# A hybrid decoder step on one core: the residual is loaded later, over the merged heads, and one expert's weights take its place in the early loads

## The chip, the cores and the metric

The kernel runs on one core of one Trainium2 chip. The metric is the device time of one execution in microseconds (us), as a median over runs. All inputs and outputs are in HBM, in float32.

## What is computed

One layer for 512 prompt tokens and 8 sample tokens (T = 520 rows of 1024 channels) that share the weights:

```
h = rmsnorm(x, norm_mix);  proj = h @ w_in                  # 9 parts: gMLP, gated DeltaNet, memory attention, gates
x = x + (g_a*o_a + g_b*o_b + g_c*o_c) @ w_o                  # merge of the three branches, residual x added
t = rmsnorm(x, norm_ffn)
...router: top group of 4, top 2 of the 8 experts in it...
for each of 32 experts:  y += (silu(t @ w_gate) * (t @ w_up) * combine) @ w_down
x = x + y;  return rmsnorm(x, norm_final), ...caches
```

The change touches the residual `x` of the merge line, the sum of squares of `rmsnorm(x, norm_ffn)`, and the first loads of `w_up` and `w_down`.

## The kernel before

Everything is channel-major: 128 partitions, 8 slices (`KD`) of 128 channels, 520 tokens along the free dimension. Each engine has its own instruction stream, written by one Python loop over the same list `SCHEDULE`; an engine takes its instructions strictly in the order of that list, and semaphores tie the engines together. All plain DMAs are issued by one engine, SyncE (SP), also in list order; a wait of SP holds back every DMA behind it.

The program has three stretches. First 48 weight blocks of 1 MiB (`raw`, split into a high part `w_h` by ScalarE and a low part `w_l` by VectorE) are multiplied with the normed input, with the DeltaNet recurrence in between. Then come four blocks of `w_o`: the merged heads of the eight head slices are made in `mrg` (events `fin`), split into `mr_h` and `mr_l` (`late_lo`, semaphore `fin_lo`, one count for each slice), and multiplied; VectorE adds the residual, `x1 = psum + x_res` (line 2209). Between the `w_o` tiles TensorE has small work: `r_mm` k (router matmuls of slice k, line 1464; the first one needs `w_r`, the router weights, loaded by SP at line 849 and scaled by GpSimd at line 2058), `turn_x` n (a transpose of part n of `x1`, line 1488, which needs VectorE's `x_rest` of part n-1, line 2228, since the PSUM bank is the same), and `sd_outer` h (line 1454). `sd_decay` h is VectorE's scaling of the state of head h (line 2521), which is loaded by `load_state_again` (line 647). `f_prep` k is ScalarE's square of `x1` slice k (line 1853) and GpSimd's addition of it to slice 0 (line 2032). Last come the 32 experts in 16 pairs: weights of a pair are 12 MiB, in `e_gate`, `e_up` and two sets of `e_down` (`e_down[side][i]`, side 0 for pairs 0, 2, 4 ..., side 1 for pairs 1, 3, ...). `load_first` issues the loads that the first pair needs and `e_down` of the second; from `load_second` on each load waits until TensorE is done with the buffer (`gate_mm`, `up_mm`, `y_mm`, `half_mm`).

Memory is laid out by hand in regions. `x_res` lies in CQ before; `e_down[1][1]` (the down weights of expert 3) has its home in CQ too, so it can't load before `x_res` is done with. `mrg` and `x1` share region M, slice by slice.

Of the kernel before, what the change touches and what calls it, by code (L numbers as in the profile page):

```python
# [20 lines left out]
ALU = mybir.AluOpType  # L21
# [6 lines left out]
T = SEQ + NS  # L28
# [3 lines left out]
NH = 8  # L32
# [254 lines left out]
def build_step(nc, a, o):  # L287

    ctx = ExitStack()
    with ctx:  # L290
# [141 lines left out]
        x_res = place("x_res", [128, KD, T], "CQ")  # L432
# [119 lines left out]
        xres_loaded = sem("xres_loaded")  # L552
# [68 lines left out]
        def _(sp):  # L621
# [69 lines left out]
            def load_first():  # L691

                kh = KD // 2
                sp.wait_ge(tile_mm, 2 * (NBLK - 1))
                sp.dma_start(e_up[:, 1], pair("w_up", 1, 1)[:, 0]).then_inc(eu_loaded, 16)
                sp.dma_start(e_up[:, 0, kh:KD], pair("w_up", 0, 1)[:, 0, kh:KD]).then_inc(eu_loaded, 16)
                sp.wait_ge(tile_mm, 2 * NBLK)
                sp.dma_start(e_gate[:], pair("w_gate", 0, 2)).then_inc(eg_loaded, 16)
                sp.dma_start(e_up[:, 0, 0:kh], pair("w_up", 0, 1)[:, 0, 0:kh]).then_inc(eu_loaded, 16)
                mmed(sp, ("sd_outer", NH - 1))  # L700
                sp.dma_start(e_down[0][1][:], pair("w_down", 1, 1)[:, 0]).then_inc(ed_loaded[0], 16)
                sp.wait_ge(xp_turned, NPART)
                load_down(2, 1)
# [55 lines left out]
            for ev in SCHEDULE:  # L759
# [80 lines left out]
                elif e == "late_loads":  # L840
                    mmed(sp, ("tr", NCH - 1))
                    sp.dma_start(x_res[:], a["x_t"].rearrange("p (k n) -> p k n", k=KD))\
                        .then_inc(xres_loaded, 16)
                elif ev == ("au", NCH - 1):
                    freed(sp, ("ss", NCH - 1))
                    sp.dma_start(o["gdn_p"].rearrange("p (h n) -> p h n", h=NH), st[:]).then_inc(out_st, 16)
                elif e == "fin_end":
                    sp.wait_ge(out_st, 16)
# [51 lines left out]
        def _(pe):  # L900
# [357 lines left out]
            for ev in SCHEDULE:  # L1258
# [209 lines left out]
                elif e == "f_norm":  # L1468
                    for k in (0, KD - 1):
                        if k == 0:  # L1470
                            pe.wait_ge(f_summed, KD - 2)
                        else:
                            pe.wait_ge(sq_ready, 16 + KD)
                        for t in range(NT):
                            last = mm(pp[3][0:TT, 0, 192 + t:193 + t], x_res[:, k, t * TT:(t + 1) * TT],
# [78 lines left out]
        def _(act):  # L1554
# [107 lines left out]
            for ev in SCHEDULE:  # L1662
# [187 lines left out]
                elif e == "f_prep":  # L1850
                    k = ev[1]
                    act.wait_ge(x1_ready, k + 1)
                    fn(x_res[:, k, :], x1[:, k, :], ACT.Square).then_inc(sq_ready, 1)
# [55 lines left out]
        def _(pool):  # L1909
# [7 lines left out]
            for ev in SCHEDULE:  # L1917
# [109 lines left out]
                elif e == "f_prep" and 0 < ev[1] < KD - 1:  # L2027
# [4 lines left out]
                    tt(x_res[:, 0, :], x_res[:, 0, :], x_res[:, k, :], ALU.add).then_inc(f_summed, 1)  # L2032
# [87 lines left out]
        def _(dve):  # L2120
# [38 lines left out]
            def tile(j, part, parts):  # L2159
# [47 lines left out]
                elif what == "wo":  # L2207
                    dve.wait_ge(xres_loaded, 16)
# [576 lines left out]
```

## Time and profile before

| what | value |
|---|---|
| time, median of 3 runs | 1329.7 us (1328.22 to 1330.25) |
| span of the profiled execution | 1331.9 us |
| TensorE matmul busy | 1258.3 us, 94% |
| VectorE, ScalarE, GpSimd busy | 488.4, 424.4, 202.0 us |
| bytes moved by DMA | 317.92 MB, 239 GB/s mean |

The profiled execution's own time is its span; it lies 2.2 us above the median of the runs. Times in rows are microseconds from the start of that span. TensorE is nearly always busy, but the chain that ended last also holds 13.6% of waiting for one load, `e_up`, all of it in the expert stretch, where the DMA engines are busy for more than nine tenths.

### The profile page before, as it was taken

Reading aid. Unit: us, or ns where it says so; the run is one execution under the profiler, and the core shown is the slowest. Engines: PE = TensorE matmul, PEld = TensorE weight load, DVE = VectorE, ACT = ScalarE, POOL = GpSimd, SP = SyncE. Lnnn points to the kernel's source line nnn. Section 1 sums busy time; section 2 is a strip of 40 time slices with the busy share of each in tenths; the row PEclk is TensorE's granted clock in tenths of the full one; section 3 lists DMA queues with packets and bytes.
Section 4 is the critical chain, followed back from the end, with each engine's and each line's share of the span. In section 5 each row is a group of like instructions: output and inputs, shape, how many; then the busy total and the mean of one; then the engine's idle time right before and its main releaser. Section 6 shows DMA issues by size and latency. Waiting matters only on the chain.

```text
span 1331.9 us, 23584 instructions
## 1 busy us (share of the span) xinstructions
PE 1258.3 (94%) x10186; PEld 982.4 (74%) x10186; DVE 488.4 (37%) x830; ACT 424.4 (32%) x730; POOL 202.0 (15%) x263
## 2 busy tenths in 40 slices
PE   5999999999999999989999896999999999999997
PEld 4999998788999999879999896644444454444443
DVE  5342343433345656463444776311111111111113
ACT  5532225343243557354456553001000010110004
POOL 1360000000122211710111054001000000100003
PEclk9999999999999999999999998999999999999998
DMA  5235338533161233432113249999999999999996
GB/s 230 94 96 169 121 127 335 204 127 118 73 231 68 92 102 99 143 104 88 57 40 112 96 168 366 418 386 430 429 430 432 402 425 431 430 429 432 431 404 179
DMA packets 68234, 317.92 MB, mean 239 GB/s; under 512 B 30111, under 2 KB 38687, under 8 KB 45489
## 3 DMA queue, kind: packets, MB, share of 16 engines
q1 hardware_dynamic: 65849, 312.80, 60.1%
q0 software_dynamic: 2304, 3.94, 0.8%
q8 instruction: 63, 1.03, 0.3%
q14 instruction: 18, 0.15, 0.0%
HBM read 296.07 MB, written 25.10 MB: 241 GB/s over the span
## 4 chain that ended last, share of the span: by engine, by line
PE 32%; DMA 16%; DVE 4%; ACT 2%; issue 2%; POOL 0%; SPq 0%; DVEq 0%; POOLq 0%; ACTq 0%
PE pp L1170 15%; DMA e_up<-in_w_up 14%; PE pp L992 6%; PE pp L1159 4%; PE pp L1042 2%; DMA yt<-y_rows 2%; PE pp L1103 1%; PE pp L1087 1%; PE pp L1047 1%; PE pp L1102 0%; DVE inv_s L585 0%; DVE inv L592 0%; DVE s_ring L2521 0%; DVE s_ring L2527 0%; PE pp L1125 0%
## 5 line engine op out<-in xcount | busy, mean ns | idle before, releaser
L992 PE MATMUL pp<-ht_h,w_h 128*128 128x260 f32 x1248 | 261.1, 290 | 0.7 <-DVE w_l L2135 0.7
L992 PE MATMUL pp<-ht_h,w_l 128*128 128x260 f32 x1248 | 251.5, 283 | 0.0
L992 PE MATMUL pp<-ht_l,w_h 128*128 128x260 f32 x1248 | 251.3, 283 | 0.0
L992 PEld LDWEIGHTS pp<-ht_h,w_h 128*128 128x128 f32 x1248 | 192.6, 189 | 5.0 <-issue 3.6
L992 PEld LDWEIGHTS pp<-ht_l,w_h 128*128 128x128 f32 x1248 | 192.6, 189 | 0.0
L992 PEld LDWEIGHTS pp<-ht_h,w_l 128*128 128x128 f32 x1248 | 192.6, 189 | 0.0
L2135 DVE TENSOR_TENSOR w_l<-raw,w_h 128x2048 fp32r<-128x2048 f32 x52 | 122.6, 2358 | 100.8 <-ACT w_h L1568 100.8
L1170 PE MATMUL pp<-e_up,xt 128*64 128x512 f32 x512 | 113.1, 594 | 11.9 <-DMA e_up<-in_w_up 11.9
L1159 PE MATMUL pp<-sel,h2p 104*128 104x128 bf16 x1920 | 114.8, 221 | 2.6 <-DVE sel L2593 2.6
L1568 ACT ACTIVATE w_h<-raw 128x2048 fp32r<-128x2048 f32 x52 | 99.6, 1916 | 47.4 <-PE pp L992 43.4
L1170 PE MATMUL pp<-e_gate,xt 128*64 128x512 f32 x512 | 112.6, 592 | 1.4 <-DVE xt L2640 1.4
L1170 PE MATMUL pp<-e_down,act_t 128*64 128x512 f32 x512 | 113.4, 595 | 0.0
L1159 PEld LDWEIGHTS pp<-sel,h2p 104*128 104x128 bf16 x1920 | 111.2, 99 | 2.9 <-DVE sel L2593 2.7
L1170 PEld LDWEIGHTS pp<-e_up,xt 128*64 128x64 f32 x512 | 35.9, 137 | 86.4 <-issue 67.4
L1170 PEld LDWEIGHTS pp<-e_gate,xt 128*64 128x64 f32 x512 | 36.8, 137 | 74.0 <-issue 74.0
L2652 DVE SCALAR_TENSOR_TENSOR act_r<-pp,slot_r,sg 128x512 f32<-128x512 f32 x16 | 12.0, 751 | 203.0 <-PE pp L1170 203.0
L2201 DVE SCALAR_TENSOR_TENSOR cacc<-xpad,params,cacc 128x512 f32<-128x512 f32 x72 | 63.3, 880 | 58.4 <-ACT cacc L1625 56.7
L1170 PEld LDWEIGHTS pp<-e_down,act_t 128*64 128x64 f32 x512 | 35.3, 137 | 65.9 <-issue 64.4
L2079 POOL TENSOR_TENSOR fill<-fill 128x1 f32<-128x1 f32 x47 | 16.3, 353 | 420.4 <-DVE y_sb L2665 268.0
L1883 ACT ACTIVATE act_t<-pp 128x512 f32<-128x512 f32 x16 | 9.6, 598 | 190.0 <-PE pp L1216 190.0
L2640 DVE TENSOR_TENSOR xt<-pp,params 128x1024 f32<-128x1024 f32 x16 | 19.6, 1225 | 86.3 <-PE pp L1159 86.3
L2665 DVE TENSOR_SCALAR y_sb<-pp,slot_w 128x512 f32<-128x512 f32 x16 | 12.0, 751 | 95.4 <-PE pp L1170 95.4
(445 smaller groups left out, 1684.7 us busy)
## 6 DMA issues: line engine op xcount, KB each, us to landing
e_down<-in_w_down SPq DMA_DIRECT2D x30, 2048.0 KB, 21.8
e_gate<-in_w_gate SPq DMA_DIRECT2D x15, 4096.0 KB, 18.9
e_up<-in_w_up SPq DMA_DIRECT2D x14, 4096.0 KB, 21.8
raw<-in_w_blk SPq DMA_DIRECT2D x52, 1024.0 KB, 5.3
kv_ring<-in_cache_k SPq DMA_DIRECT2D x8, 1024.0 KB, 6.8
kv_ring<-in_cache_v SPq DMA_DIRECT2D x8, 1024.0 KB, 4.9
s_ring<-in_state_gdn SPq DMA_DIRECT2D x16, 512.0 KB, 5.1
e_up<-in_w_up SPq DMA_DIRECT2D x3, 2048.0 KB, 17.3
```

The source lines that it names most:

```text
L992: last = mm(dst, w_[:, k, cs], x_[:, k, ts], start=(k == 0 and q == 0), stop=(k == KD - 1 and q == 2))
L1042: last = mm(out[:, u, :], lhs(u), rhs(u), start=True, stop=True)
L1047: last = nc.tensor.transpose(out[:, u, :], src(u), const("ident"))
L1087: last = mm(out[:, u, 0:64].rearrange("p (a n) -> p a n", a=2), m_t[n % 2][:, h, :], t_lo[:, h, :].rearrange("p (a x n) -> p a x n", a=2, ...
L1103: last = mm(out[:, u, 64:128].rearrange("p (a n) -> p a n", a=2), x_mid[:, h, :], up[:, h, :].rearrange("p (a x n) -> p a x n", a=2, x=2)[ ...
L1159: last = mm(pp[0][:, k // 4, (k % 4) * 128:(k % 4 + 1) * 128], src[:, t, k * 128:(k + 1) * 128], sel[:, t, :, :], start=(i == 0), stop=(i ...
L1170: last = mm(out[rows], lhs[:, rows], w, start=start, stop=stop, skip_group_check=True)
L1568: fn(w_h[b % 2][:], raw[b % 3][:], ACT.Copy).then_inc(hi_ready, 1)
L2079: return tt(fill[:, 4 + i:5 + i], fill[:, 3:4], fill[:, 3:4], ALU.mult)
L2135: tt(w_l[b % 3][:], raw[b % 3][:], w_h[b % 2][:].bitcast(F32), ALU.subtract).then_inc(lo_ready, 1)
L2201: ins = stt(c_[:, 0:SEQ], x_[:, tap:tap + SEQ], param("w_conv", 4 * SLOT[t] + tap), c_[:, 0:SEQ], ALU.mult, ALU.add)
L2640: tt(xt[:].rearrange("p (a k) n -> p a k n", a=2), pp[0][:].rearrange("p a (k n) -> p a k n", n=128), param("norm_ffn").rearrange("p (a k ...
```

## The change

1. `x_res` moves from region CQ to region M, over `mrg`, and `x1` is now computed in place. A slice of `x_res` may be loaded only when the merged head slice under it has been split. The load is cut in two: slices 0 and 1 when `fin_lo` is 2, slices 2 to 7 when `fin_lo` is 8. Both DMAs stand in SP's stream ahead of what was there.
2. At the place where `x_res` was loaded, SP now loads `e_down[1][1]` (2 MiB); `load_first` ends with one `e_down` load of 2 MiB, not two.
3. The squares of `f_prep` go to one slot `f_one` of 520 words and are summed in `f_sum` (the old `rstd`); ScalarE's square of slice k waits for GpSimd's addition of slice k-1. Before, eight slices of `x_res` held them.
4. In `load_first`, the 1 MiB piece of `e_up` for expert 0 (upper four slices) is issued before the 2 MiB piece for expert 1, with a wait for one `w_o` block less.

```diff
-        x_res = place("x_res", [128, KD, T], "CQ")
+        x_res = place("x_res", [128, KD, T], "M")
+        f_sum, f_one = rstd, place("f_one", [128, T], "MKV", 3072)
...
+                sp.wait_ge(tile_mm, 2 * (NBLK - 2))
+                sp.dma_start(e_up[:, 0, kh:KD], pair("w_up", 0, 1)[:, 0, kh:KD]).then_inc(eu_loaded, 16)
                 sp.wait_ge(tile_mm, 2 * (NBLK - 1))
                 sp.dma_start(e_up[:, 1], pair("w_up", 1, 1)[:, 0]).then_inc(eu_loaded, 16)
-                sp.dma_start(e_up[:, 0, kh:KD], pair("w_up", 0, 1)[:, 0, kh:KD]).then_inc(eu_loaded, 16)
...
                 sp.wait_ge(xp_turned, NPART)
-                load_down(2, 1)
+                sp.dma_start(e_down[1][0][:], pair("w_down", 2, 1)[:, 0]).then_inc(ed_loaded[1], 16)
...
                 elif e == "late_loads":
                     mmed(sp, ("tr", NCH - 1))
-                    sp.dma_start(x_res[:], a["x_t"].rearrange("p (k n) -> p k n", k=KD))\
-                        .then_inc(xres_loaded, 16)
+                    sp.dma_start(e_down[1][1][:], pair("w_down", 3, 1)[:, 0]).then_inc(ed_loaded[1], 16)
...
+                elif ev == ("fin", 1):
+                    sp.wait_ge(fin_lo, 2)
+                    sp.dma_start(x_res[:, 0:2], xk[:, 0:2]).then_inc(xres_loaded[0], 16)
                 elif e == "fin_end":
+                    sp.wait_ge(fin_lo, NH)
+                    sp.dma_start(x_res[:, 2:KD], xk[:, 2:KD]).then_inc(xres_loaded[1], 16)
                     sp.wait_ge(out_st, 16)
                     sp.dma_start(w_r[:], a["w_router"].rearrange("p (k n) -> p k n", k=KD))\
...
-                            last = mm(pp[3][0:TT, 0, 192 + t:193 + t], x_res[:, k, t * TT:(t + 1) * TT],
+                            last = mm(pp[3][0:TT, 0, 192 + t:193 + t], square[:, t * TT:(t + 1) * TT],
...
                     act.wait_ge(x1_ready, k + 1)
-                    fn(x_res[:, k, :], x1[:, k, :], ACT.Square).then_inc(sq_ready, 1)
+                    if k > 1:
+                        act.wait_ge(f_summed, k - 1)
+                    fn((f_one if k else f_sum)[:], x1[:, k, :], ACT.Square).then_inc(sq_ready, 1)
...
-                    tt(x_res[:, 0, :], x_res[:, 0, :], x_res[:, k, :], ALU.add).then_inc(f_summed, 1)
+                    tt(f_sum[:], f_sum[:], f_one[:], ALU.add).then_inc(f_summed, 1)
...
-                    dve.wait_ge(xres_loaded, 16)
+                    dve.wait_ge(xres_loaded[t >= 2], 16)
```

SP's stream around the `fin` events, before the change: `x_res` is loaded whole, then come the stored state, two blocks of `w_o`, the router weights, four states and the last block.

```order
L842 DMA x_res_166<-in_x_t 128x4160
L846 DMA out_gdn_p<-st_171 128x1024
L625 DMA raw1_176<-in_w_blk 128x2048
L625 DMA raw2_177<-in_w_blk 128x2048
L849 DMA w_r_174<-in_w_router 128x288
L647 DMA s1_ring0_144<-in_state_gdn 128x1024
L647 DMA s1_ring1_145<-in_state_gdn 128x1024
L647 DMA s1_ring2_146<-in_state_gdn 128x1024
L647 DMA s1_ring3_147<-in_state_gdn 128x1024
L625 DMA raw0_175<-in_w_blk 128x2048
```

The same place with the change.

```order
L844 DMA e_down11_197<-in_w_down 128x4096
L847 DMA out_gdn_p<-st_172 128x1024
L626 DMA raw1_177<-in_w_blk 128x2048
L850 DMA x_res_166<-in_x_t 128x1040
L626 DMA raw2_178<-in_w_blk 128x2048
L853 DMA x_res_166<-in_x_t 128x3120
L855 DMA w_r_175<-in_w_router 128x288
L648 DMA s1_ring0_144<-in_state_gdn 128x1024
L648 DMA s1_ring1_145<-in_state_gdn 128x1024
L648 DMA s1_ring2_146<-in_state_gdn 128x1024
L648 DMA s1_ring3_147<-in_state_gdn 128x1024
L626 DMA raw0_176<-in_w_blk 128x2048
```

Two DMAs are new among them: 1040 words a partition ahead of block 50 (`raw2`), and 3120 words a partition ahead of the router weights, which themselves now stand behind the wait for `fin_lo` 8.

The end of SP's stream before the expert loop, before the change.

```order
L651 DMA out_gdn_s<-s1_ring2_146 128x1024
L695 DMA e_up_192<-in_w_up 128x4096
L696 DMA e_up_192<-in_w_up 128x2048
L698 DMA e_gate_191<-in_w_gate 128x2x4096
L699 DMA e_up_192<-in_w_up 128x2048
L701 DMA e_down01_194<-in_w_down 128x4096
L660 DMA e_down10_195<-in_w_down 128x4096
L660 DMA e_down11_196<-in_w_down 128x4096
```

The same with the change.

```order
L652 DMA out_gdn_s<-s1_ring2_146 128x1024
L696 DMA e_up_193<-in_w_up 128x2048
L698 DMA e_up_193<-in_w_up 128x4096
L700 DMA e_gate_192<-in_w_gate 128x2x4096
L701 DMA e_up_193<-in_w_up 128x2048
L703 DMA e_down01_195<-in_w_down 128x4096
L705 DMA e_down10_196<-in_w_down 128x4096
```

The two `e_up` pieces have changed places behind the same store of a state, and the second `e_down` load is gone from here. On TensorE, VectorE, ScalarE and GpSimd no instruction has moved; only operands and waits differ.

## Rows read from the trace of the kernel before

**Rows 1.** The page: DMA and bytes in 40 slices; the last chain by line.

```profile
DMA  5235338533161233432113249999999999999996
GB/s 230 94 96 169 121 127 335 204 127 118 73 231 68 92 102 99 143 104 88 57 40 112 96 168 366 418 386 430 429 430 432 402 425 431 430 429 432 431 404 179
...
PE pp L1170 15%; DMA e_up<-in_w_up 14%; PE pp L992 6%; PE pp L1159 4%; PE pp L1042 2%; DMA yt<-y_rows 2%; PE pp L1103 1%; PE pp L1087 1%; PE pp L1047 1%; PE pp L1102 0%; DVE inv_s L585 0%; DVE inv L592 0%; DVE s_ring L2521 0%; DVE s_ring L2527 0%; PE pp L1125 0%
```

**Rows 2.** What TensorE waited for: 840 to 920 us, then 920 to 1300 us.

```profile
PE pp L1170 <- DVE xt L2640: 1.4, 1, 1.4
...
PE pp L1170 <- DMA e_up<-in_w_up: 11.9, 8, 2.4
```

**Rows 3.** SP's timeline, 714 to 880 us: start, us, queue, line, DMA.

```profile
721.19 0.33 SPq L842 DMA_DIRECT2D x_res<-in_x_t  x1
...
749.57 0.43 SPq L849 DMA_DIRECT2D w_r<-in_w_router  x1
762.08 1.75 SPq L647 DMA_DIRECT2D s_ring<-in_state_gdn  x4
765.87 0.33 SPq L625 DMA_DIRECT2D raw<-in_w_blk  x1
...
813.67 0.46 SPq L695 DMA_DIRECT2D e_up<-in_w_up  x1
...
857.72 0.37 SPq L725 DMA_DIRECT2D e_up<-in_w_up  x1
872.11 0.82 SPq L660 DMA_DIRECT2D e_down<-in_w_down  x2
```

**Rows 4.** Stretches: busy time of PE, PEld, DVE, ACT, POOL; clock, DMA share, GB/s.

```profile
765.00:770.00 5.00, 4.43 (x40) 4.25 (x38) 3.55 (x5) 3.11 (x4) 2.38 (x2) 1.00 1.03 401
...
868.00:870.00 2.00, 2.00 (x12) 0.72 (x10) 0.00 (x0) 0.00 (x0) 0.00 (x0) 1.00 0.97 418
870.00:872.00 2.00, 2.00 (x12) 0.67 (x10) 0.00 (x0) 0.69 (x1) 0.00 (x0) 1.00 0.29 123
872.00:874.00 2.00, 2.00 (x12) 0.62 (x10) 1.59 (x3) 0.00 (x0) 0.83 (x2) 1.00 0.64 123
```

**Rows 5.** DMA issues of 745 to 752 us, then of 762 us: median us to landing.

```profile
raw<-in_w_blk SPq DMA_DIRECT2D x1, 1024.0 KB, 4.8
w_r<-in_w_router SPq DMA_DIRECT2D x1, 144.0 KB, 4.8
...
s_ring<-in_state_gdn SPq DMA_DIRECT2D x1, 512.0 KB, 3.6
```

**Rows 6.** Timeline of TensorE and GpSimd, 754 to 781 us.

```profile
769.37 1.02 PE L1464 MATMUL pp<-w_r,x 128*104 128x36 f32 x10
774.41 0.62 PE L1488 MATMUL pp<-consts,x 128*104 128x128 f32 x4
...
754.40 1.23 POOL L2058 TENSOR_TENSOR w_r<-w_r,params 128x288 f32<-128x288 f32 x1 [14.59 <-DMA w_r<-in_w_router]
769.13 1.89 POOL L2066 TENSOR_TENSOR u_diag<-u_st,consts 72x1024 fp32r<-72x1024 f32 x1
775.21 1.32 POOL L2032 TENSOR_TENSOR x_res<-x_res 128x520 f32<-128x520 f32 x1 [4.18 <-ACT x_res L1853]
```

**Rows 7.** Timeline of VectorE, 761 to 799 us.

```profile
761.97 1.49 DVE L2232 TENSOR_TENSOR mr_l<-mrg,mr_h 128x520 fp32r<-128x520 f32 x2
763.37 2.28 DVE L2135 TENSOR_TENSOR w_l<-raw,w_h 128x2048 fp32r<-128x2048 f32 x1
...
766.78 1.22 DVE L2521 TENSOR_TENSOR s_ring<-s_ring,s_bc 128x1024 f32<-128x1024 f32 x1
769.45 3.73 DVE L2135 TENSOR_TENSOR w_l<-raw,w_h 128x2048 fp32r<-128x2048 f32 x1 [1.45 <-ACT w_h L1568]
773.10 0.68 DVE L2228 TENSOR_TENSOR x_rest<-pp,h2p 104x512 f32<-104x512 f32 x1
773.75 0.70 DVE L2209 TENSOR_TENSOR x<-pp,x_res 128x520 f32<-128x520 f32 x1
```

**Rows 8.** ScalarE's squares, the third and the last of eight.

```profile
774.49 0.64 ACT L1853 ACTIVATE x_res<-x 128x520 f32<-128x520 f32 x1 [3.02 <-DVE x L2209]
...
817.43 0.64 ACT L1853 ACTIVATE x_res<-x 128x520 f32<-128x520 f32 x1 [3.01 <-DVE x L2209]
```

More of the change, by code:

```diff
@@ L551, in build_step @@
         sd_hi, sd_lo = sem("sd_hi"), sem("sd_lo")
-        xres_loaded = sem("xres_loaded")
+        xres_loaded = [sem(f"xres_loaded{i}") for i in range(2)]
         x1_ready = sem("x1_ready")
@@ L1473, in _ @@
                             pe.wait_ge(sq_ready, 16 + KD)
+                        square = f_one if k else f_sum
                         for t in range(NT):
-                            last = mm(pp[3][0:TT, 0, 192 + t:193 + t], x_res[:, k, t * TT:(t + 1) * TT],
+                            last = mm(pp[3][0:TT, 0, 192 + t:193 + t], square[:, t * TT:(t + 1) * TT],
                                       const("ones")[:, 0:1], start=False, stop=True, skip_group_check=True)
```

## The prediction

> **What bounds the kernel now.** I read the page first. In its 40 slices the DMA engines are at nine tenths from slice 25 on, at about 430 GB/s, and the chain that ended last holds 14% of waiting for `e_up` [rows 1]. So bytes taken out of the expert stretch look like money. The second view, TensorE's waits, says when: between 840 and 920 us it never waits for a DMA, only 1.4 us for `xt`; the waits for `e_up`, 11.9 us in 8 places, all come after 920 us [rows 2]. The third view, SP's timeline beside 2 us windows, says why these are two different matters. After `e_up` of pair 1, issued at 857.72, nothing is issued until 872.11, where SP has waited for TensorE to finish with the first down weights [rows 3]. The DMA engines are still full at 868 to 870, fall to a share of 0.29 in 870 to 872, and only recover within 872 to 874 [rows 4]. There is a hole: the queue has run dry and waits for TensorE. Whatever is loaded earlier than 870 us only widens it. Behind it every load is again tied to TensorE's progress, and that to the moment when expert pair 0 starts, 843 us. The kernel's end therefore follows the start of the experts, one to one; and that start follows the stretch from 765 to 843 us, in which TensorE works nearly without a gap and everything is chained to it.
>
> **The change part by part.** The sum is made against the profiled span, 1331.9 us, and is carried over to the median, 1329.7 us.
>
> *`e_down[1][1]` early.* 2 MiB leave the queue behind 821 us and are moved at 721 us instead, where `x_res`, 2.13 MB, was issued [rows 3]: the same load in the same quiet place, no cost there. At 430 GB/s [rows 1] the later queue is shorter by 2.10 / 0.430 = 4.9 us, and the hole at 870 us becomes 4.9 us longer. Cover: TensorE's own work up to 872 us. Worth 0. Were the hole not there, it would be worth up to 4.9 us; I keep that end for a rival.
>
> *The `e_up` pieces swapped.* The wait that is relaxed is not what holds SP: the first of these DMAs is issued at 813.67, right behind the store of the last states, which needs VectorE's last state update, and not before [rows 3]. 1 MiB goes 2 MiB sooner, behind the same instruction, and both are needed only at 850 us. Worth 0.
>
> *One sum, one slot.* The same eight squares and six additions. Square k now waits for addition k-1. Square 2 ran at 774.49 and the last at 817.43, some 8 us apart on average [rows 8], and an addition takes 1.32 us right behind its square [rows 6]. Worth 0. If GpSimd were late by more than 5 us it would cost ScalarE the difference.
>
> *`x_res` at `fin`.* Slices 0 and 1: SP waits for `fin_lo` 2 (about 752.5 us) with block 50 queued behind, which goes some 4 us later. ScalarE wants it only after 767 us, behind two finished `w_o` tiles; hidden. Slices 2 to 7: 1.60 MB, behind `fin_lo` 8. VectorE ends the last `mr_l` at 761.97 + 1.49 = 763.46 [rows 7]. Queued behind that DMA are now the router weights (before: issued at 749.57), the four states (before: 762.08) and block 51 [rows 3]. The data themselves are wanted at 773.75 [rows 7], and land well before. But who waits for the two next?
>
> (a) Router weights. Before, 1 MiB and 144 KB issued together, at 749.2 and 749.57, had landed 4.8 us after the second's issue [rows 5], so 5.2 us after the first's. Now 0.55 MB more stand ahead of the same 144 KB; at 401 GB/s [rows 4] that is 1.4 us: 763.46 + 5.2 + 1.4 = 770.05. GpSimd's scaling takes 1.23 us: 771.3. TensorE's first router matmuls stood at 769.37 [rows 6]. TensorE waits 1.9 us, with all its following tiles behind.
>
> (b) State 0. It landed 3.6 us after its issue with nothing ahead [rows 5], and VectorE used it at 766.78. Now it comes behind the router weights, by 0.52 / 0.401 = 1.3 us: 771.35. VectorE is in order: `sd_decay` 0 (1.22 us), then `w_l` of block 50 (2.28 us alone, 3.73 us where GpSimd's `u_diag` of 1.89 us ran beside it), then `x_rest` 0 (0.68) [rows 6, 7]. Alone they end at 775.55, against 773.78 before, 1.8 us later. But GpSimd, held back by the same router weights, now does an addition (1.32) and `u_diag` (1.89) from 771.3 to 774.5, just beside VectorE's two. From the 3.73 against 2.28, a GpSimd overlap of 1.57 us cost VectorE 1.45, nine tenths of it; 3.2 us of overlap would cost 2.9, and `x_rest` 0 would end at 778.45, 4.7 later. The second transpose on TensorE, 774.41 before [rows 6], needs `x_rest` 0, and had 0.6 us of slack over it. So TensorE's delay is the larger of 1.9 and (1.8 to 4.7) - 0.6, that is 1.9 to 4.0 us. I take 3.0, the middle: some of the overlap will be there, since both engines are released within 0.1 us of each other, but not every operation collides in full.
>
> Nothing later gives this back: the following stalls of this stretch (`x_rest` 3, the last slices, the router's chain of VectorE) hang on TensorE's own transposes. Sum: 0 + 0 + 0 + 3.0. The profiled span would be 1334.9, the median 1329.7 + 3.0 = 1332.7 us.
>
> Two rules of the Trainium skill bear on this. "DMA: Bandwidth & Descriptors", Queues, rings and completion order, says that each DMA engine takes a queue's descriptors in ring order; by that rule the small router load can't pass `x_res`, and the trace agrees (1 MiB and 144 KB together took 4.8 us [rows 5]). The same page, Anatomy of one DMA, gives 2.0 us plus bytes over 436 GB/s; 1.74 MB would then land 6.0 us after the issue, and term (a) would be an estimated 1.3 us instead of 1.9. "Perfetto Trace Analysis", Optimizing Scalar/DVE Operations, says GpSimd and VectorE share an SBUF read port; the 3.73 against 2.28 us [rows 7] agree.
>
> **The rivals.**
>
> *Faster: the 4.9 us come through.* This needs the hole at 870 us to be absent, or small, so that the queue behind 872 us starts with less in it, and pair 3 onward (where TensorE waits for `e_up` [rows 2]) sees its weights earlier. For it: the DMA engines are the fullest resource of the whole second half [rows 1]. Against it: the share of 0.29 [rows 4]. It decides as soon as the queue still holds more than 3.0 us of work at 872 us. Then 1329.7 + 3.0 - 4.9 = 1327.8 us. "Perfetto Trace Analysis", Identifying the Most-Contended Engine, would have one work on the engine with the highest use first, and promises this outcome. Chance 0.12.
>
> *Only the router weights are waited for.* State 0 lands earlier than I think (the DMAs overlap) or VectorE and GpSimd hardly collide. Then term (a) stands alone, 1.3 to 2.5 us, with 1.9 the value: 1331.6 us. For it: the slack of 0.6 us on `x_rest` 0 and VectorE's idle time of 1.45 us before `w_l` [rows 7]. Chance 0.28.
>
> *No effect.* `w_r` is landed by 768.1 in spite of the DMA ahead; then nobody is late: 1329.7 us. It would take a transfer of 1.6 MB in under 3 us, which no row shows. Chance 0.08.
>
> *The pile-up as forecast or worse*, 2.7 to 5 us: 1332.7 us. Chance 0.52.
>
> **How the numbers follow.** What a measurement of this kernel can tell from no change is about 0.2%, 2.7 us. The forecast case lies beyond it, on the slow side: slower 0.52. The two middle rivals lie within it: 0.36. The third counts as faster, 1.9 us under the median and by its upper end (no delay kept) 4.9: 0.12. The likeliest case alone has 1332.4 to 1333.7, since 4.0 is its bound. The range takes in the two middle ones and something for a slower collision: 1329.5 to 1334.8; it leaves out the faster case and little else.
>
> **What would show it right or wrong.** In the changed profile: the router weights are issued about 764 and land about 770; GpSimd's scaling ends about 771.3; TensorE has a new wait of 1.5 to 2.5 us ahead of the first router matmuls; `sd_decay` 0 waits about 4.5 us for its state; `w_l` of block 50 takes 3 to 4 us; the second transpose stands 2 to 4 us later than 774.41, and so does the first DMA of `load_first` (816 to 818 instead of 813.67) and the start of the gate matmuls (846 to 847.5). The hole at the second pair's down weights is then some 6 to 8 us long, with TensorE never waiting for a DMA before pair 3. I am wrong if the gate matmuls start within 1 us of where they did, or if they start late and the end doesn't follow, which would mean that the queue had mattered after all.

## The result and the profile after

| | time, median of runs | runs |
|---|---|---|
| with the change | 1335.28 us | 20, 1330.42 to 1340.02 |
| before | 1330.63 us | 20, 1327.14 to 1334.69 |

The ratio is 1.0033, with a 95% interval of 1.0024 to 1.0043: slower by 4.4 us, between 3.2 and 5.7. The measured time lies 0.5 us above the upper end of the predicted range. The run that was profiled took 1335.01 us with a span of 1332.7 us; 2.3 us lie around the span. If as much lay around the span of before, 1331.9, that profile shows an execution of 1334.2 us, an estimate, 3.6 above its median. So the spans, 0.8 us apart, say little. Places are therefore compared below by their distance from one anchor that lies ahead of all that changed work: the start of VectorE's last `mr_l` (761.97 before [rows 7], 759.96 after).

Two lines of the page answer to [rows 1]. TensorE is as busy (1258.7 against 1258.3 us). Counted from 0, slices 27 to 38 run at about 430 GB/s as before, but slices 25 and 26, where the experts start, fell from 418 and 386 to 374 and 363: over 33.3 us each that is 2.2 MB, about the 2 MiB that are loaded earlier now.

```profile
PE 1258.7 (94%) x10186; PEld 983.1 (74%) x10186; DVE 488.9 (37%) x830; ACT 424.2 (32%) x730; POOL 201.8 (15%) x263
...
GB/s 229 96 98 165 121 127 338 201 128 126 64 231 84 76 103 102 138 106 86 57 40 111 119 195 361 374 363 430 429 432 431 406 421 431 430 432 430 432 411 188
```

SP's timeline after, as in [rows 3]: the early 2 MiB of `e_down`, then the two pieces of `x_res` with the router weights and the states behind the second.

```profile
719.54 0.33 SPq L844 DMA_DIRECT2D e_down<-in_w_down  x1
...
750.90 0.33 SPq L850 DMA_DIRECT2D x_res<-in_x_t  x1
751.27 0.43 SPq L626 DMA_DIRECT2D raw<-in_w_blk  x1
761.48 0.33 SPq L853 DMA_DIRECT2D x_res<-in_x_t  x1
761.85 0.43 SPq L855 DMA_DIRECT2D w_r<-in_w_router  x1
762.33 2.56 SPq L648 DMA_DIRECT2D s_ring<-in_state_gdn  x4
...
815.47 0.46 SPq L696 DMA_DIRECT2D e_up<-in_w_up  x1
...
859.93 0.37 SPq L727 DMA_DIRECT2D e_up<-in_w_up  x1
874.32 0.82 SPq L661 DMA_DIRECT2D e_down<-in_w_down  x2
...
1291.37 2.46 SPq L891 DMA_DIRECT2D yt<-y_rows  x5
```

The router weights were issued at 749.57 before and are issued at 761.85 now, 14.3 us later by the anchor; they land 6.8 us after their issue, where it was 4.8 [rows 5]. VectorE's timeline after, as in [rows 7], shows who waits for the state behind them (in square brackets: idle time before, and what ended it):

```profile
759.96 1.49 DVE L2241 TENSOR_TENSOR mr_l<-mrg,mr_h 128x520 fp32r<-128x520 f32 x2
...
769.89 1.78 DVE L2530 TENSOR_TENSOR s_ring<-s_ring,s_bc 128x1024 f32<-128x1024 f32 x1 [5.02 <-DMA s_ring<-in_state_gdn]
771.70 3.87 DVE L2144 TENSOR_TENSOR w_l<-raw,w_h 128x2048 fp32r<-128x2048 f32 x1
775.50 0.68 DVE L2237 TENSOR_TENSOR x_rest<-pp,h2p 104x512 f32<-104x512 f32 x1
```

GpSimd beside it, as in [rows 6]: scaling, addition, `u_diag`, without a gap between them.

```profile
768.68 0.67 POOL L2067 TENSOR_TENSOR w_r<-w_r,params 128x288 f32<-128x288 f32 x1 [30.53 <-DMA w_r<-in_w_router]
769.30 1.28 POOL L2041 TENSOR_TENSOR rstd<-rstd,f_one 128x520 f32<-128x520 f32 x1
770.55 2.88 POOL L2075 TENSOR_TENSOR u_diag<-u_st,consts 72x1024 fp32r<-72x1024 f32 x1
```

And TensorE, as in [rows 6]: L1470 are the router matmuls, L1495 the transposes.

```profile
769.45 1.08 PE L1470 MATMUL pp<-w_r,x 128*104 128x36 f32 x10 [1.91 <-issue]
770.36 0.62 PE L1495 MATMUL pp<-consts,x 128*104 128x128 f32 x4
...
776.23 0.65 PE L1495 MATMUL pp<-consts,x 128*104 128x128 f32 x4 [1.51 <-DVE x_rest L2237]
...
845.57 4.94 PE L1176 MATMUL pp<-e_gate,xt 128*64 128x512 f32 x22 [1.40 <-DVE xt L2649]
```

The same matmuls and the load of `yt` (the output of the experts, read back at the end) in the kernel before:

```profile
843.36 7.09 PE L1170 MATMUL pp<-e_gate,xt 128*64 128x512 f32 x32 [1.40 <-DVE xt L2640]
...
1289.19 2.02 SPq L885 DMA_DIRECT2D yt<-y_rows  x5
```

The loss can be read off these rows. The first router matmuls stand 9.49 us behind the anchor, where they stood 7.40: 2.1 us. The second transpose stands 16.27 behind it, where it stood 12.44: 3.8 us. The first gate matmul of the experts stands 85.61 behind it, where it stood 81.39 (843.36): 4.2 us. Call this last distance D; it serves for every run below. From there on both kernels run in step: `yt` is loaded 445.80 us after the first gate matmul, 445.83 before. The stretch behind the load of `yt` took 41.3 us, 42.7 before; over the profiles of all fourteen kernels it lies anywhere between 39.2 and 43.8, and no run says why. That and the anchor, 2.0 us earlier than before, make 4.2 us into the 0.8 by which the spans differ.

The DMA queue of the expert stretch has two holes now, in windows as in [rows 4]:

```profile
846.00:848.00 2.00, 2.00 (x12) 0.74 (x10) 0.00 (x0) 0.00 (x0) 0.00 (x0) 1.00 0.70 279
848.00:850.00 2.00, 2.00 (x12) 0.69 (x10) 0.00 (x0) 0.00 (x0) 0.18 (x1) 1.00 0.03 8
850.00:852.00 2.00, 2.00 (x12) 0.65 (x10) 0.00 (x0) 0.00 (x0) 0.00 (x0) 1.00 0.84 262
...
870.00:872.00 2.00, 2.00 (x12) 0.60 (x10) 0.00 (x0) 0.00 (x0) 0.00 (x0) 1.00 0.58 246
872.00:874.00 2.00, 2.00 (x12) 0.69 (x10) 0.00 (x0) 0.69 (x1) 0.00 (x0) 1.00 0.00 0
874.00:876.00 2.00, 2.00 (x12) 0.72 (x10) 1.59 (x3) 0.00 (x0) 0.74 (x1) 1.00 0.63 123
```

Against 430 GB/s the last column lacks 3.4 us of transfer in the first three rows and 4.3 in the other three, 7.7 us together; the windows 870 to 874 of before lack 2.9 by the same count [rows 4]. So 2 MiB taken out of the queue (4.9 us) became 4.8 us of idle queue, and TensorE's waits for `e_up` remain nearly what they were, 11.7 us where 11.9 us stood, in 8 places as before [rows 2]:

```profile
PE pp L1176 <- DMA e_up<-in_w_up: 11.7, 8, 2.4
```

### The profile page after: what moved, and what is told of

It is laid out like the page before. It is cut to its first block, busy times and chain, and to the rows that moved or that the text cites. A ratio compares the mean times of both kernels' runs of the same rounds, so it can differ in the third digit from the quotient of the medians.

```text
span 1332.7 us, 23591 instructions
## 1 busy us (share of the span) xinstructions
PE 1258.7 (94%) x10186; PEld 983.1 (74%) x10186; DVE 488.9 (37%) x830; ACT 424.2 (32%) x730; POOL 201.8 (15%) x263
## 4 chain that ended last, share of the span: by engine, by line
PE 33%; DMA 16%; DVE 3%; ACT 3%; issue 2%; POOL 0%; SPq 0%; DVEq 0%; POOLq 0%; ACTq 0%
PE pp L1176 15%; DMA e_up<-in_w_up 14%; PE pp L998 6%; PE pp L1165 4%; PE pp L1048 2%; DMA yt<-y_rows 2%; PE pp L1109 1%; ACT qkv L1780 1%; DMA s_ring<-in_state_gdn 1%; PE pp L1093 1%; PE pp L1053 1%; PE pp L1108 0%; DVE s_ring L2530 0%; PE pp L1131 0%; PE pp L1121 0%
## 5 line engine op out<-in xcount | busy, mean ns | idle before, releaser
L1176 PE MATMUL pp<-e_up,xt 128*64 128x512 f32 x512 | 113.1, 594 | 11.7 <-DMA e_up<-in_w_up 11.7
```

Of the source, the lines that this page charges most:

```text
L1176: last = mm(out[rows], lhs[:, rows], w, start=start, stop=stop, skip_group_check=True)
```

## The experiments

Each of the twelve kernels was run beside the kernel before, 12 times (k5 and k12 6 times), and each ratio is to that kernel, with its 95% interval. "T2" is the distance in us from the anchor to the second transpose (before 12.44), D that to the first gate matmul (before 81.39); both come from one profile of each kernel.

| run | this, us | before, us | ratio | T2 | D |
|---|---|---|---|---|---|
| the change | 1335.28 | 1330.63 | 1.0033 (1.0024 to 1.0043) | 16.27 | 85.61 |
| k1, router weights first | 1332.72 | 1331.40 | 1.0015 (1.0000 to 1.0030) | 13.54 | 84.17 |
| k2, GpSimd's order | 1334.34 | 1331.40 | 1.0025 (1.0012 to 1.0039) | 14.64 | 82.79 |
| k3, router weights and state 0 first | 1331.53 | 1331.40 | 1.0004 (0.9991 to 1.0016) | 12.46 | 81.30 |
| k4, no early down weights | 1334.42 | 1331.40 | 1.0028 (1.0011 to 1.0044) | 15.89 | 86.15 |
| k5, 4 MiB copied | 1336.45 | 1330.55 | 1.0050 (1.0035 to 1.0064) | 15.99 | 84.44 |
| k6, before with half release | 1329.78 | 1330.55 | 0.9993 (0.9981 to 1.0005) | 12.44 | 80.66 |
| k7, k3 with half release | 1328.94 | 1330.55 | 0.9986 (0.9973 to 0.9999) | 12.46 | 81.31 |
| k8, k3, no early down weights | 1332.22 | 1330.55 | 1.0014 (0.9999 to 1.0028) | 12.46 | 81.31 |
| k9, before with late `x_res` | 1334.78 | 1331.64 | 1.0022 (1.0007 to 1.0037) | 15.96 | 84.41 |
| k10, k3 with quarter release | 1328.66 | 1331.64 | 0.9980 (0.9965 to 0.9995) | 12.46 | 81.43 |
| k12, router weights last | 1341.09 | 1331.64 | 1.0065 (1.0041 to 1.0090) | 21.42 | 91.86 |
| k13, k7, no early down weights | 1329.63 | 1330.15 | 1.0000 (0.9986 to 1.0015) | 12.46 | 81.28 |

From T2 to D every kernel does the same work, and yet it took between 68.2 us (k2, k6) and 70.6 us (k1): TensorE's granted clock falls to its lower level somewhere in this stretch and rises again, sooner in some profiles than in others. So D can be off by more than a microsecond, and T2 is the better measure of the stall.

My theory after the result: the loss is the place of the second `x_res` DMA in SP's queue, in two parts, the router weights (a) and state 0 (b), the second enlarged by GpSimd working beside VectorE; the early down weights are worth nothing while the queue has a hole. The rivals: only the router weights count; or the loss lies in something else (the sum of squares, the swap, the early load), or in bandwidth.

### Which of the things behind `x_res` is waited for: k1, k3, k2

k1 takes the router weights out from behind the late DMA:

```diff
                 elif e == "fin_end":
-                    sp.wait_ge(fin_lo, NH)
-                    sp.dma_start(x_res[:, 2:KD], xk[:, 2:KD]).then_inc(xres_loaded[1], 16)
                     sp.wait_ge(out_st, 16)
                     sp.dma_start(w_r[:], ...).then_inc(small_loaded, 16)
+                    sp.wait_ge(fin_lo, NH)
+                    sp.dma_start(x_res[:, 2:KD], xk[:, 2:KD]).then_inc(xres_loaded[1], 16)
```

> The changed kernel, with the router weights issued ahead of the wait for fin_lo 8, as before the change; x_res slices 2 to 7 still stand ahead of the four states. Measure: D, from the start of the last mr_l to the first gate matmul, 81.4 us before and 85.6 with the change. Theory (queue position: two waits, router weights and state 0): the wait ahead of the first router matmuls, 1.9 us, is gone; state 0 still lands 8 us after the last mr_l, but GpSimd's addition and u_diag are long over, so w_l takes 2.3 and not 3.9 us; TensorE's delay is 1.5 us, D about 82.9, time about 1.5 us over before. Rival (the in-place x1 or the single slot for squares costs the time): D stays at 85.6.

VectorE and TensorE in k1:

```profile
769.11 1.23 DVE L2530 TENSOR_TENSOR s_ring<-s_ring,s_bc 128x1024 f32<-128x1024 f32 x1 [4.42 <-DMA s_ring<-in_state_gdn]
770.37 2.29 DVE L2144 TENSOR_TENSOR w_l<-raw,w_h 128x2048 fp32r<-128x2048 f32 x1
...
767.16 1.02 PE L1470 MATMUL pp<-w_r,x 128*104 128x36 f32 x10
...
773.32 0.64 PE L1495 MATMUL pp<-consts,x 128*104 128x128 f32 x4 [0.95 <-DVE x_rest L2237]
```

TensorE's router wait is gone, and so is the collision: `w_l` takes 2.29 us, less even than the 3.73 of before, since GpSimd, no longer held back, did its part earlier. The state is still waited for, and 1.1 us are left at the second transpose. D is 2.8 above before, more than was expected; the other 1.7 us are mostly the clock, which in this profile was at the lower level already for the ten matmuls of `f_one` (1.87 us, and 1.05 with the change). The ratio fell from 1.0033 to 1.0015; the intervals overlap.

k3 puts state 0 ahead of the large piece too:

```diff
                     sp.dma_start(w_r[:], ...).then_inc(small_loaded, 16)
+                    load_state_again(0)
+                    sp.wait_ge(fin_lo, NH)
+                    sp.dma_start(x_res[:, 2:KD], xk[:, 2:KD]).then_inc(xres_loaded[1], 16)
-                    for h in range(4):
+                    for h in range(1, 4):
```

> The changed kernel, with the router weights ahead of the wait for fin_lo 8 and state 0 ahead of x_res slices 2 to 7; states 1 to 3 behind them. All else of the change stays: x_res over the merged heads, x1 in place, one slot for squares, expert 3's down weights early. Theory: both waits are gone, x_res lands some 7.5 us after the last mr_l and is wanted after 11.8; D back at 81.4, time within 0.5 us of before, since the early down weights give nothing. Rival 1 (other parts cost): D stays above 83. Rival 2 (the early down weights are worth something once the stall is gone): time 2 to 5 us under before.

```profile
764.86 1.22 DVE L2531 TENSOR_TENSOR s_ring<-s_ring,s_bc 128x1024 f32<-128x1024 f32 x1
767.53 3.72 DVE L2145 TENSOR_TENSOR w_l<-raw,w_h 128x2048 fp32r<-128x2048 f32 x1 [1.45 <-ACT w_h L1576]
...
772.50 0.62 PE L1496 MATMUL pp<-consts,x 128*104 128x128 f32 x4
```

These are the rows of before again, nearly the same `w_l` (3.72 us, 3.73 before) and the same 1.45 us of idle time ahead of it [rows 7]; T2 and D are back to within 0.1 us, and the ratio is 1.0004, 0.5 us over before (-1.2 to 2.1). Its interval lies wholly below that of the change. So the cost of the change is in the order of SP's queue: everything else of the change is still in k3.

k2 leaves the queue alone and moves only GpSimd's scaling of the router weights behind `f_prep` 0 and 1, `sd_decay` 0 and `sd_diag` 1 in the list.

```diff
-    out += [("sd_diag", 0), ("w_r_gain",), ("f_prep", 0), ("f_prep", 1), ("sd_decay", 0), ("sd_diag", 1)]
+    out += [("sd_diag", 0), ("f_prep", 0), ("f_prep", 1), ("sd_decay", 0), ("sd_diag", 1), ("w_r_gain",)]
```

> The changed kernel, with GpSimd's scaling of the router weights moved behind its first addition and u_diag 1, so that these run before the router weights land and don't share the moment with VectorE's sd_decay 0 and w_l. Theory: w_l falls from 3.9 to 2.3 us and sd_decay 0 from 1.8 to 1.2; the second transpose is no longer late for x_rest 0; the router wait of 1.9 us stays. D about 83.7, time about 2.1 us over before. Rival (the collision of GpSimd and VectorE is hidden behind the router wait): D stays at 85.6.

```profile
771.12 1.23 DVE L2530 TENSOR_TENSOR s_ring<-s_ring,s_bc 128x1024 f32<-128x1024 f32 x1 [4.86 <-DMA s_ring<-in_state_gdn]
772.38 2.29 DVE L2144 TENSOR_TENSOR w_l<-raw,w_h 128x2048 fp32r<-128x2048 f32 x1
...
770.89 1.08 PE L1470 MATMUL pp<-w_r,x 128*104 128x36 f32 x10 [2.00 <-issue]
```

Both waits for DMAs are still there, 2.00 and 4.86 us, but now `sd_decay` takes 1.23 and `w_l` 2.29 us, against 1.78 and 3.87 with the change. T2 falls by 1.6 us, to 2.2 above before, where the router wait alone holds it; that is what the collision costs at T2, in one profile. D is shorter than T2 would have it, because TensorE's clock in the stretch of the router and the gathers was higher in this profile (0.56 and 0.76 against 0.50 and 0.68). By the runs the collision is not shown: 1.0025 against 1.0033 is 1.1 us, and the intervals overlap.

### The queue's place alone, and more of it: k9, k12

k9 is the kernel before with one edit: `x_res` stays in its old region, and only its slices 2 to 7 are loaded at `fin_end`, as the change does.

```diff
                 elif e == "late_loads":
-                    sp.dma_start(x_res[:], ...).then_inc(xres_loaded, 16)
+                    sp.dma_start(x_res[:, 0:2], xk[:, 0:2]).then_inc(xres_loaded, 16)
...
                 elif e == "fin_end":
+                    sp.wait_ge(fin_lo, NH)
+                    sp.dma_start(x_res[:, 2:KD], xk[:, 2:KD]).then_inc(xres_rest, 16)
```

> The kernel before the change, with x_res still in its old region, but slices 2 to 7 loaded where the change loads them: behind the wait for fin_lo 8, ahead of the router weights and the states. Squares, x1, expert 3's down weights as before the change. Theory (the place in the queue alone costs the time): router wait of 1.6 to 2.1 us, second transpose 3.5 to 3.9 us later than the 12.4 us behind the last mr_l, D 85 to 86, time 3.5 to 4.5 us over before, ratio near 1.003. Rival (the overlaid region, the in-place sum or the single slot carry part of it): less than 2.5 us over before.

```profile
767.67 1.80 DVE L2523 TENSOR_TENSOR s_ring<-s_ring,s_bc 128x1024 f32<-128x1024 f32 x1 [4.68 <-DMA s_ring<-in_state_gdn]
769.50 3.87 DVE L2137 TENSOR_TENSOR w_l<-raw,w_h 128x2048 fp32r<-128x2048 f32 x1
...
767.25 1.25 PE L1466 MATMUL pp<-w_r,x 128*104 128x36 f32 x10 [1.59 <-issue]
```

The stall stands there whole, with the 1.80 and the 3.87 us of the change; T2 is 3.5 above before, D 3.0. Neither region M, nor the sum in one slot, nor the early load is needed for it. The time, 2.9 us over before (0.9 to 4.9), is less than the 3.5 to 4.5 that were expected; that the rest of the change adds up to a microsecond is not excluded by this run.

k12 is the change with the router weights behind the four states as well, another 2 MiB.

```diff
-                    sp.dma_start(w_r[:], ...).then_inc(small_loaded, 16)
                     for h in range(4):
                         load_state_again(h)
+                    sp.dma_start(w_r[:], ...).then_inc(small_loaded, 16)
```

> The changed kernel with the router weights moved behind the four states as well, so that 2.1 MB more stand ahead of them. Theory (transfers of this queue are served in order, and TensorE waits for the router weights): the wait ahead of the first router matmuls grows by 2.1 MB / 0.41 = 5.1 us, from 1.9 to about 7 us; state 0 lands 0.4 us sooner; the second transpose is 7 to 7.5 us late and D about 89, time about 7 us over before. Rival (small transfers slip past large ones): the wait stays near 2 us, time as the changed kernel.

```profile
774.09 1.92 PE L1470 MATMUL pp<-w_r,x 128*104 128x36 f32 x10 [6.62 <-issue]
775.81 1.07 PE L1495 MATMUL pp<-consts,x 128*104 128x128 f32 x4
```

The weights land 9.1 us after their issue, and TensorE waits 6.62. But the matmuls behind the wait are slow too: the ten take 1.92 us, not 1.02. The windows show why; the clock is the third column from the end.

```profile
772.00:774.00 2.00, 0.00 (x0) 0.00 (x0) 0.69 (x1) 0.00 (x0) 0.69 (x2) 0.50 1.08 440
774.00:776.00 2.00, 1.92 (x11) 1.95 (x12) 0.00 (x0) 0.00 (x0) 2.00 (x2) 0.50 0.44 184
776.00:778.00 2.00, 2.00 (x12) 1.99 (x11) 0.45 (x1) 0.60 (x1) 1.07 (x1) 0.50 0.01 4
```

TensorE's granted clock fell to its lower level, 1.2 GHz, during the wait, and stayed there until past 778 us. From the first router matmul to the second transpose TensorE needed 7.22 us, where it needed 5.04 before: the low clock adds 2.2 us to the 6.8 by which the router matmuls are late. T2 is 9.0 above before, where 7 to 7.5 were expected. D is 91.86, 10.5 above before; the ratio of 1.0065, 8.6 us, is smaller, with an interval of 5.5 to 12, and the profiled execution, 1345.33 us, was the slowest of the six.

### The early load and the holes: k4, k8, k5

k4 is the change without the early `e_down[1][1]`; `load_first` loads both again. k8 is the same edit made on k3, without the stall.

```diff
-                sp.dma_start(e_down[1][0][:], pair("w_down", 2, 1)[:, 0]).then_inc(ed_loaded[1], 16)
+                load_down(2, 1)
...
-                    sp.dma_start(e_down[1][1][:], pair("w_down", 3, 1)[:, 0]).then_inc(ed_loaded[1], 16)
```

> The changed kernel without the early load: expert 3's down weights load at the end of the first loads again, nothing takes their early place. Theory (the queue runs dry twice before pair 2's down weights, 3.3 us near 848 and 4.3 us near 873, so that 4.9 us of transfers fit in): time as with the change, within 0.5 us, D 85.6, the idle stretches of the DMA engines before 876 us shrink by 4.9 us. Rival (the earlier 2 MiB did shorten the expert stretch and hid part of a larger stall): time 3 to 5 us over the changed kernel.

```profile
850.00:852.00 2.00, 2.00 (x12) 0.62 (x10) 0.00 (x0) 0.00 (x0) 0.00 (x0) 1.00 1.00 418
...
872.00:874.00 2.00, 2.00 (x12) 0.61 (x10) 0.00 (x0) 0.69 (x1) 0.00 (x0) 1.00 0.44 188
874.00:876.00 2.00, 2.00 (x12) 0.72 (x10) 1.32 (x3) 0.00 (x0) 0.42 (x1) 1.00 0.45 90
```

The hole near 848 us is filled, one at 872 to 876 stays (2.7 us by the count in bytes, as in the kernel before), and the time is not to be told from that of the change (1.0028, intervals overlapping).

> As the run with both first, but without the early load of expert 3's down weights: x_res over the merged heads, x1 in place and one slot for squares alone. Theory: time as before and as with both first, within 0.5 us; D 81.4. Rival (the early load is worth its 4.9 us where no stall hides it): 2 to 5 us slower than the run with both first.

1.0014 against k3's 1.0004. The difference, some 1.3 us, is less than half the width of either interval; the profile of k8 has one load, that of pair 5's `e_up`, at 131.9 us behind the first gate matmul, where before has it at 129.9. That the early load is worth a little is possible, and not shown. k8 itself stands 1.9 us over before (-0.1 to 3.7), with T2 and D as before; whether the new place of `x_res` or the one slot costs something that the early load gives back in k3 stays open.

k5 goes the other way: the change with 4 MiB more in the queue behind the first loads, copied from HBM to HBM and used by nobody.

```diff
+                for i in range(2):
+                    sp.dma_start(copy_to[i], a["w_down"][8 + i]).then_inc(copied, 16)
```

> The changed kernel with 4 MiB more for the DMA engines: behind the last of the first loads two copies of 2 MiB each from HBM to HBM, which nobody waits for until the end. At the rate of loads, 430 GB/s, they take 9.8 us; the two idle stretches together are 7.6 us. Theory: D unchanged at 85.6; about 2.2 us of work spills over the second idle stretch and TensorE's waits for e_up from pair 3 on grow by that, time about 2 us over the changed kernel (more if a copy within HBM costs the engines more than a load of its size). Rival (transfers before 876 us are never on the path, whatever their size): no change. Second rival (they always are): 9.8 us over the changed kernel.

```profile
856.00:858.00 2.00, 2.00 (x19) 0.62 (x16) 0.12 (x1) 0.00 (x0) 0.00 (x0) 1.00 0.65 229
...
870.00:872.00 2.00, 2.00 (x12) 0.60 (x10) 0.00 (x0) 0.69 (x1) 0.00 (x0) 1.00 1.03 442
872.00:874.00 2.00, 2.00 (x12) 0.70 (x10) 1.59 (x3) 0.00 (x0) 0.76 (x2) 1.00 0.97 418
```

The hole at 870 us is gone. But while the copies run the engines do not move 430 GB/s throughout: the four windows from 852 to 860 have 229 to 295, which is 3.1 us of transfer missing. The loads of `e_up` from pair 2 on are issued late against before, by 1.2, 3.1, 3.7 and 6.1 us for the first four and by some 4 for most of the rest; TensorE waits for `e_up` already in pair 1; and the load of `yt` comes 4.0 us later behind the first gate matmul (449.81). The copies need about 9.8 us at 430 GB/s; the holes held 7.7. So the bytes were partly free and cost time beyond the holes: 4.0 us, where the plain count gives an excess of 2. By the ratios, 1.0050 against 1.0033, it is another 2.3 us, and these intervals overlap.

### Making use of the hole: k6, k7, k13, k10

If a hole waits for TensorE to release a buffer, the buffer could be released in pieces. In k6 (on before) and k7 (on k3) SP loads the first two quarters of pair 2's down weights when TensorE is through with those quarters of pair 0 (`half_mm`), and not when it is through with all four.

```diff
+                sp.wait_ge(half_mm, 2)
+                for i in range(2):
+                    sp.dma_start(e_down[0][i][:, 0:2], pair("w_down", 4 + i, 1)[:, 0, 0:2]).then_inc(down_half, 16)
                 sp.wait_ge(y_mm, 2)
-                load_down(4, 0)
+                for i in range(2):
+                    sp.dma_start(e_down[0][i][:, 2:4], pair("w_down", 4 + i, 1)[:, 0, 2:4]).then_inc(ed_loaded[0], 16)
```

> The kernel before the change, with one edit: the down weights of pair 2 are loaded in two halves, the first as soon as TensorE is done with the first half of pair 0's (3.5 us before it is done with all), to fill the idle stretch of 2.6 us before 873 us. Theory (the expert stretch follows the queue from 873 us on): the waits for e_up from pair 3 to 7 shrink by 2.6 us together, time 2 to 2.6 us under before. Rival (each load is tied to TensorE anyway, so filling the stretch gives nothing): no change.

0.9993 (0.9981 to 1.0005), 0.9 us faster with 1.6 either way: unclear, and less than the 2 to 2.6 that were expected. D is 80.66, and the load of `e_up` for pair 4 was issued 0.8 us sooner, but pair 5's 2.4 later, and `yt` was where it was (445.65).

> The changed kernel with router weights and state 0 ahead of x_res (as in the run that puts both first) and the half release of the down weights. With the 2 MiB of the early load gone from the queue, it runs dry earlier, so all 3.5 us between the half release and the full one count. Theory: D 81.4, time 3 to 3.5 us under before, and about 0.9 us better than the half release on the kernel before. Rival (early load worth nothing in any case): the same gain as the half release on the kernel before, 2 to 2.6 us.

```profile
869.25 0.81 SPq L731 DMA_DIRECT2D e_down<-in_w_down  x2
872.68 0.80 SPq L734 DMA_DIRECT2D e_down<-in_w_down  x2
```

The first half is issued 3.4 us ahead of the second. The windows from 868 to 872 have DMA shares of 0.76 and 0.89, and the loads of `e_up` come at 98.7, 128.2, 158.0 us and so on behind the first gate matmul, 1 to 2.4 us sooner than before; `yt` comes at 443.4, 2.4 sooner. 0.9986 (0.9973 to 0.9999): 1.9 us faster, where 3 to 3.5 were expected.

k13 is k7 without the early load.

> The run with both first and half release, but without the early load of expert 3's down weights. Theory (the early load is worth something as soon as the half release lets the queue start earlier): the idle stretch to be filled is only 2.6 us, so the expert stretch shortens by 1 us less than with the early load: loads of e_up from pair 4 on about 1.5 us nearer to the first gate matmul than before, time 1 to 2 us under before. Rival (the early load gives nothing even so): time and distances as with the early load, 2.4 us nearer.

1.0000 (0.9986 to 1.0015), `yt` at 444.68, 1.2 sooner than before. So with the early 2 MiB `yt` comes 1.3 us sooner, and the ratio is lower by 0.0014. In k3 against k8 it is lower by 0.0010, but in the change against k4 higher by 0.0005, and each pair of intervals overlaps. What the early load is worth, about 1 or 2 us or nothing, is not shown, and neither is that it needs the half release.

k10 is k3 with the first half released in quarters; for this pair 0's down matmuls run over the quarters outside and the halves of the output inside.

```diff
+                for f in range(2):
+                    sp.wait_ge(half_mm, 2 + f)
+                    for i in range(2):
+                        sp.dma_start(e_down[0][i][:, f], pair("w_down", 4 + i, 1)[:, 0, f]).then_inc(down_half, 16)
```

> As the run with both first and half release, with a finer release: pair 0's down matmuls run quarter by quarter, and pair 2's down weights load in two quarters and a half, each as its quarter is free. In the half-release run the DMA engines still idle for some 0.7 us near 870 us. Theory: 0.3 to 0.7 us better than half release, time 2 to 3 us under before, ratio 0.998 to 0.9985. Rival (TensorE's reordered down matmuls or the smaller DMAs cost more than that): no better than half release, or slower.

```profile
866.00:868.00 2.00, 2.00 (x12) 0.71 (x10) 0.00 (x0) 0.00 (x0) 0.00 (x0) 1.00 0.89 311
...
PE pp L1183 <- DMA e_up<-in_w_up: 8.7, 6, 2.4
```

No window from 864 to 876 has a share below 0.89, though at only 285 to 311 GB/s in three of them; counted in bytes 2.1 us of transfer are missing there, where k3 misses 4.8 in the same windows. TensorE waits 8.7 us for `e_up` from 860 us on, where it was 11.9 (8.3 in k7), and the time is 0.9980 (0.9965 to 0.9995) of before, 2.7 us faster: the lowest ratio of all, and faster than both kernels. It isn't to be told from k7, so the finer release is not shown to add anything.

## Why the prediction was wrong in its number and right in its reasons

**The step that failed: the delay of `x_res` at `fin`, taken as 3.0 us.** The mechanism was right and its size too small. The prediction bounded TensorE's delay by 1.9 and 4.0 and took the middle, which puts `x_rest` 0 3.6 us late: 1.8 for the state and 1.8 for the collision, of the 2.9 that a full overlap would cost. Measured, `x_rest` 0 started 15.54 us behind the anchor against 11.13, 4.4 us later. Less the 0.6 of slack that is the 3.8 seen at the second transpose. Two parts of it were larger than thought:

- The state landed later. It was used 9.93 us behind the anchor, where 9.38 were predicted, 0.5 later. The 1.6 MB and 144 KB ahead of it took 7.2 us, not 5.2 + 1.4.
- The collision cost more. `sd_decay` 0 took 1.78 us and `w_l` 3.87, 2.1 us more together than the 1.22 and 2.28 alone. The two engines ran side by side for 3.5 us, where 3.2 had been thought the most. But the cost stayed under the bound of 2.9, because GpSimd took a part of it: its `u_diag`, which began beside `sd_decay`, took 2.88 instead of 1.89 us.

The same stall stands in k4, k5 and k9, where T2 is 3.5 above before; the collision is the same there, and the state was used only 0.2 later than predicted in k4 and k9. So the step was short by 0.4 to 0.8 us. k2, which removes the overlap, puts the share of the collision at T2 at 1.6 us; the rest of it hides behind the router wait.

**The median of before.** It was 1329.7 from 3 runs and 1330.63 from 20, so 0.9 us of the miss have nothing to do with the kernel; from the second median the same range would have reached 1335.7 and held the result. With 3.8 us the second median gives 1334.4; the measured difference of 4.4 (3.2 to 5.7) is as much as D shows, 4.2. What the last 0.4 us between the second transpose and the experts is can't be told from the changing clock of that stretch.

**Router weights (a): right, with luck in the number.** Predicted a wait of 1.9 us, measured 1.91. Two errors cancel in it: the landing, counted from the end of the last `mr_l`, came after 7.2 us and not 6.6, and the scaling took 0.67 instead of 1.23 us (two of VectorE's operations ran beside it in the row that the price was read from, and none does now). In k4, k5 and k9 the weights landed 0.3 to 0.4 us sooner after their issue, and the waits are 1.54, 1.63 and 1.59. "DMA: Bandwidth & Descriptors" of the Trainium skill, Queues, rings and completion order, says that each DMA engine takes a queue's descriptors in ring order; k1, the change and k12 agree, with 5.4, 6.8 and 9.1 us from issue to landing for the same 144 KB. The 6.0 us that the prediction worked out from the formula of that page come out 1.2 short of the 7.2; the page's section is on DMAs issued by GpSimd, and these are SP's.

**State 0 (b): right in kind, mis-sized as said.** k1 shows it alone, without the collision: 1.1 us at the second transpose.

**`e_down[1][1]` early, worth 0: right in its size, not in its picture.** The hole grew by 4.8 us where 4.9 were forecast, and TensorE waited for no DMA ahead of pair 3; but it is two holes. The queue now also runs dry at 847 to 851 us, since the gate weights of pair 1 wait there for TensorE (issued at 849.26). I had looked for one hole only, at 870. The rival of a faster kernel fell by this: the queue was the fullest resource of this stretch, and idle just behind the place that the bytes were taken from. The rule that the rival named, to work on the engine with the highest use first ("Perfetto Trace Analysis" of the Trainium skill, Identifying the Most-Contended Engine), did not fall with it. It promises no gain for every byte taken away, and the gains of k7 and k10 come from work on this very queue.

**The swap and the one slot, worth 0: right as far as k3 shows.** k3 holds both, and its D is 81.30 against 81.39. No run takes them out one by one.

**Nothing gives it back: right.** From the first gate matmul to the load of `yt` the two kernels are in step to 0.1 us, and the runs differ by as much as D. The absolute times given as signs did not all come true (the first DMA of `load_first` stood at 815.47 and not at 816 to 818, the gate matmuls at 845.57 and not at 846 to 847.5), because everything in this profile, the anchor too, stands 2.0 us earlier.

**The other rivals.** "Only the router weights" fell by k1, in whose trace 1.1 us remain without any router wait. "No effect" fell by the interval of the change, 1.0024 to 1.0043, and by k9.

## What to carry to other kernels

A DMA that is moved in a queue costs whoever waits for the ones behind it, and those may be small loads with a far tighter date than its own; put them first, as k3 does. When two engines are released by neighbouring DMAs of one queue, expect them to collide throughout, and price it near the bound (here 2.1 us of 2.9). Bytes taken out of a full queue gave nothing to be measured here, because it has holes behind them that wait for a buffer; look for all such holes up to the first wait of the consumer. The two kernels whose interval lies below the kernel before, k7 and k10, both have the order of k3 and release the buffer in pieces. A median of three runs was 0.9 us off that of twenty; with effects of this size the base wants more runs first.

## What the runs showed of the hardware

- Of two operations of VectorE and GpSimd side by side, one was slowed, and in these rows it was the one that started second. Before, `u_diag` started 0.3 us ahead of `w_l`: it kept its 1.89 us, and `w_l` of 128x2048 took 3.73 and not 2.28. With the change the addition kept 1.28 us, and `sd_decay`, started 0.6 us behind it, took 1.78 and not 1.22; `u_diag`, started beside `sd_decay`, took 2.88; and `w_l`, started beside `u_diag`, took 3.87. No run was made to test this order.
- After a wait of 1.59 us in k9 the granted clock of TensorE was 0.50 in 768 to 770 us (1.2 GHz) and 0.65 in the next window, and the ten router matmuls took 1.25 us; after one of 1.91 us in the profile of the change it stayed 1.00, and they took 1.08. At T2 that made no difference, since both waited for `x_rest` there. After 6.62 us in k12 it was 0.50 from 772 to 778 us, the end of the wait included, and T2 came 2.2 us later for it. So a wait can cost more than its own length.
- The clock of the stretch from the router to the experts differed between profiles of the same work (0.50 to 0.57, then 0.67 to 0.78), and D of k1 and k2 with it by more than a microsecond, up for the one and down for the other; the ratio over the runs, not D, decides there.
